# Spreading the sample-state update of an HGRN2 layer over the prompt's chunk loop

## The chip, the cores and the metric

The kernel runs on all 8 cores of one Trainium2 chip. Each core has one prompt of 2048 tokens and 16 of the 128 sample tokens; nothing is exchanged between cores. The metric is the device time in microseconds of the slowest core, lower is better. PE is TensorE, DVE is VectorE, ACT is ScalarE, POOL is GpSimd, SP is SyncE, which here only issues transfers. Every engine works through its own instructions in the order of the program and waits on semaphores.

## The reference, cut to what matters

A trunk of four layers; layers 0 and 2 are HGRN2 (a gated linear recurrence in chunks of 64 tokens), layers 1 and 3 a spatially gated MLP. The change is in the HGRN2 layers only. What they compute for each head:

```python
def step(S, inp):                       # one chunk of the prompt
    qb, kb, vb, gb = inp
    b = jnp.cumsum(gb, axis=1)
    o_inter = jnp.einsum('bthk,bhkv->bthv', qb * jnp.exp(b), S)
    ...
    o = o_inter + jnp.einsum('btsh,bshv->bthv', att, vb)
    S = jnp.exp(b_last)[..., None] * S + jnp.einsum('bshk,bshv->bhkv', k_dec, vb)
    return S, o
...
o = rmsnorm(o, g_norm).reshape(B, L, D_INNER).astype(h.dtype)
return (o * jax.nn.silu(z)) @ w_out, S
```

For a sample there is one token, so that S' = f S + k v^T and o = S'^T q, with its own S (128 x 256 for each of 8 heads) that is read from and written to HBM.

## The kernel before, in words

Tokens are columns. A layer goes over them in two passes of 1024 columns (p = 0 and 1); pass 1 also has the core's 16 sample tokens as a third block of 16 columns. In an HGRN2 layer a pass goes through eight heads. The order of all instructions is written out by hand; a small helper (`k.op`) puts the waits in front of each instruction from the buffers that it reads and writes. Two properties of the helper matter here. A buffer is one object whatever part of it is used. A PSUM buffer that is only read counts as written (`excl`), so that its readers go one after the other.

For one head, `mid` makes q and k tiles (`qf_s2`), the value and gate tiles of the first three token tiles (`vz(0)` to `vz(2)`: eight matmuls of 512 columns into a PSUM bank, a DVE cast of v at L453, an ACT silu of z at L454), transposes k (`trs`, then an ACT copy `kT`), and goes through nine steps. Step s is, in this order:

- `stage_a(s)`, for chunks 2s and 2s+1: PE matmul into `pD[0]`, `pD[1]` (L494), DVE update of the state `Sf` (L496), ACT cast of it to `Sb` (L499); then PE `pAtt` (L500) and a DVE mask (L502);
- `stage_b(s-1)`: three PE matmuls (L514 to L516), an ACT square with sum (L521), a DVE product with the gate (L524);
- `vz(s+3)`, which has work in steps 0 to 4 and, in pass 1, in step 5 (`vz(8)`, the sample block);
- the projections of the next head, `s1(0)` in step 2, `s1(1)` in step 5, and in pass 1 the 16 sample columns `s1(2)` in step 6: PE matmuls (L389), ACT (L393, L394), DVE (L395), POOL, a DVE scan and a DVE reciprocal (L402).

In pass 1 the sample states follow after the nine steps, in a section of their own (L576 to L602). The sample keys are transposed and spread (`Am`, L578), the sample queries too (`Qp`, L581). Then for each of 16 samples: PE matmul k v^T into `pD` (L589), DVE update of the state in place in `ssm` (L590), ACT cast of the new state to `snb` (L592), and two samples later the PE matmul with `Qp` into `pO` (L599), which adds up all 16. `ssm` is four buffers of two samples each; after each pair SP stores the buffer and loads the pair four further on into it. `post_b` and `tail` (norm, transposes) and, after each odd head, the output projection follow. There are 16 such heads: 8 in each of 2 layers, in pass 1 alone.

Of the kernel before, what the change touches and what calls it, by code (L numbers as in the profile page):

```python
# [119 lines left out]
def build(depth_run=4):  # L120
# [34 lines left out]
    with es:  # L155
        k = K(nc, es)
# [171 lines left out]
        def layer_A(i, j, es2):  # L328
            def sb2(name, shape, dt=F32):
                return es2.enter_context(nc.sbuf_tensor(name + "_L%d" % i, shape, dt))  # L330
# [35 lines left out]
            for p in range(2):  # L366
                norm_pass(p, C_NMIX, i)
                def make_head(h):
# [106 lines left out]
                    def mid(nxt):  # L475
                        qf_s2(0)
                        qf_s2(1)
                        vz(0)
# [95 lines left out]
                        if p == 1:
                            k.dma("sp", sp_out[j, h, :, :], Sf[:, h, :], reads=[Sfb[h]])
                            k.op("pe", lambda: nc.tensor.transpose(out=pM[0:16, 0:128], in_=kkS, identity=ident_f), reads=[smb, cbuf], writes=[pMb])  # L576
                            k.op("dve", lambda: nc.vector.tensor_copy(out=kkST[:, :], in_=pM[0:16, 0:128]), reads=[pMb], writes=[kkSTb])
                            k.op("dve", lambda: nc.vector.tensor_tensor(out=Am[:, :, :], in0=kkST[:, :].unsqueeze(1).to_broadcast([16, 16, 128]),  # L578
                                                                       in1=csb[0:16, C_ID:C_ID + 16].unsqueeze(2).to_broadcast([16, 16, 128]),
                                                                       op=ALU.mult), reads=[kkSTb, cbuf], writes=[Amb])  # L580
                            k.op("dve", lambda: nc.vector.tensor_tensor(out=Qp[:, :, :], in0=qS.unsqueeze(2).to_broadcast([128, 16, 16]), in1=id16, op=ALU.mult),  # L581
                                 reads=[smb, cbuf], writes=[Qpb])
                            for b in range(18):
                                if b < 16:
                                    g2, bb = b // 2, b % 2
                                    sm_, smb_ = ssm[g2 % 4], ssmb[g2 % 4]
                                    pd = pD[b % 2][:, 0:256]
                                    pdb = pDb[b % 2]
                                    k.op("pe", lambda b=b, pd=pd: nc.tensor.matmul(pd, lhsT=Am[:, b, :], rhs=vs[:, :], start=True, stop=True), reads=[Amb, vsb], writes=[pdb])  # L589
                                    k.op("dve", lambda b=b, bb=bb, pd=pd, sm_=sm_: nc.vector.scalar_tensor_tensor(out=sm_[:, bb, :], in0=sm_[:, bb, :], scalar=fS[:, b:b + 1], in1=pd, op0=ALU.mult, op1=ALU.add),  # L590
                                         reads=[pdb, smb], writes=[smb_])
                                    k.op("act", lambda b=b, bb=bb, sm_=sm_: nc.scalar.copy(out=snb[b % 3][:, :], in_=sm_[:, bb, :]), reads=[smb_], writes=[snbb[b % 3]])  # L592
                                    if bb == 1:
                                        k.dma("sp", ss_out[j, h, :, g2 * 2:(g2 + 1) * 2, :], sm_[:, :, :], reads=[smb_])
                                        if g2 + 4 < 8:
                                            k.dma("sp", sm_[:, :, :], st_in[j, h, :, (g2 + 4) * 2:(g2 + 5) * 2, :], writes=[smb_])
                                if b >= 2:
                                    b1 = b - 2
                                    k.op("pe", lambda b1=b1: nc.tensor.matmul(pO[0:16, 0:256], lhsT=Qp[:, b1, :], rhs=snb[b1 % 3][:, :], start=(b1 == 0), stop=(b1 == 15)),  # L599
                                         reads=[Qpb, snbb[b1 % 3]], writes=[pOb])  # L600
# [279 lines left out]
```

How the kernel before makes its waits and increments, by code:

```python
    def wait(self, ev):  # L42
        if ev is None:
            return
        if self.seen.get(ev.sem.num, 0) < ev.val:
            self.h.wait_ge(ev.sem, ev.val)
            self.seen[ev.sem.num] = ev.val
# [27 lines left out]
    def op(self, eng, fn, reads=(), writes=()):  # L75
        E = self.E[eng]
        ex = [b for b in reads if b.excl]
        if ex:
            reads = [b for b in reads if not b.excl]
            writes = list(writes) + [b for b in ex if b not in writes]
        self._deps(E, reads, writes)
        ins = fn()
        E.cnt += 1
        assert E.cnt < 60000
        ins.then_inc(E.sem, 1)
        ev = Ev(E.sem, E.cnt)
        for b in reads:
            b.rs[E.sem.num] = ev
        for b in writes:
            b.w = ev
            b.rs = {}
        return ev
# [1 line left out]
    def dma(self, q, out, in_, reads=(), writes=()):  # L94
        E = self.E[q]
        self._deps(E, reads, writes)
        pb = writes[0] if writes else reads[0]
        if pb.dsem is None:
            self.nb += 1
            pb.dsem = self.es.enter_context(self.nc.semaphore("d%d_%s" % (self.nb, pb.name)))
        pb.dcnt += 16
        assert pb.dcnt < 60000
        E.h.dma_start(out=out, in_=in_).then_inc(pb.dsem, 16)
        ev = Ev(pb.dsem, pb.dcnt)
        for b in reads:
            b.rs[pb.dsem.num] = ev
        for b in writes:
            b.w = ev
            b.rs = {}
        if not writes:
            self.stores.append(ev)
        return ev
```

## Time and profile before

| | us |
|---|---|
| runs shown | 5101.27 and 5105.0, median 5103.14 |
| the profiled execution | 5106.74 |
| its span on the slowest core | 5105.7 |
| spans of the 8 cores | 5079.2 to 5105.7 |

| engine | busy us | share of the span |
|---|---|---|
| PE | 3345.9 | 66% |
| DVE | 2583.2 | 51% |
| ACT | 1562.4 | 31% |
| POOL | 318.9 | 6% |

No engine is busy all the time; the engines take turns and wait for each other. A row of the timeline reads: start, duration (of the whole group where it is x2 or x8), engine, line, operation and tiles, and in brackets the idle time of the engine before it with what ended it. PEclk is the granted TensorE clock as a share of 2.4 GHz.

### The profile page before, as it was taken

To read this page: it belongs to the slowest core of one execution; us is meant where nothing else is said; L and a number is where in the kernel's file an instruction comes from. 1 tells how busy PE (TensorE), PEld (TensorE's weight loads), DVE (VectorE), ACT (ScalarE), POOL (GpSimd) and SP (SyncE) were. 2 spreads that over 40 slices of the span, in tenths; PEclk is the share of its full clock that TensorE was granted. 3 is DMA by queue.
4 is the path that set the end of the run, shared out by engine and by line. 5 is a ranking of instruction groups with operands and counts; after the bars stand their busy time and mean duration, and the time that the engine had idled before them with its cause. 6 is when DMAs were issued, how large, how long until landed. Compare 5 with 4: busy or idle time off the path is not lost.

```text
span 5105.7 us, 55831 instructions; the slowest of 8 cores (5079.2 to 5105.7 us)
## 1 busy us (share of the span) xinstructions
PE 3345.9 (66%) x15400; PEld 1409.9 (28%) x15400; DVE 2583.2 (51%) x4536; ACT 1562.4 (31%) x3692; POOL 318.9 (6%) x436
## 2 busy tenths in 40 slices
PE   5665675545556788958756567645555568975886
PEld 1222232212222333323322222212222223432332
DVE  4444564444445366455554555544444455663555
ACT  2333333232232422511333323332222324234123
POOL 1111000000000000000011110100010000000000
PEclk8777787767677899979977778767777689997998
DMA  4111211222121332333111111222212222323221
GB/s 105 34 33 21 39 32 47 55 79 67 46 63 43 60 56 50 61 66 57 38 25 34 34 21 33 44 71 59 55 47 56 72 54 50 67 46 72 50 50 67
DMA packets 77981, 262.72 MB, mean 51 GB/s; under 512 B 8144, under 2 KB 10192, under 8 KB 63056
## 3 DMA queue, kind: packets, MB, share of 16 engines
q0 software_dynamic: 30464, 159.43, 17.3%
q1 hardware_dynamic: 47216, 99.72, 6.1%
q8 instruction: 136, 2.23, 0.2%
q14 instruction: 165, 1.35, 0.1%
HBM read 372.06 MB, written 46.47 MB: 82 GB/s over the span
## 4 chain that ended last, share of the span: by engine, by line
PE 47%; DVE 20%; issue 12%; ACT 9%; DMA 8%; POOL 2%; DVEq 1%; SPq 0%; ACTq 0%; POOLq 0%
PE pB L274 6%; PE pA L274 5%; DMA ss_out<-ssm_L 4%; PE pD L734 4%; DVE hnT L261 4%; PE pM L255 3%; PE pB L449 3%; PE pA L303 2%; DVE T L247 2%; PE pB L672 2%; PE pA L734 2%; PE pA L672 2%; PE pB L734 2%; PE pB L389 2%; DVE Sf_L L496 2%
## 5 line engine op out<-in xcount | busy, mean ns | idle before, releaser
L494 PE MATMUL pD<-vh_L,kT_L 64*128 64x256 bf16 x512 | 107.4, 309 | 469.0 <-DVE Sf_L L496 410.7
L274 PE MATMUL pB<-gT_L,wr 128*128 128x512 bf16 (+1 forms) x1280 | 322.8, 377 | 138.7 <-DVE gT_L L767 42.3
L499 ACT CAST Sb_L<-Sf_L 128x256 bf16<-128x256 f32 x480 | 194.9, 406 | 648.9 <-DVE Sf_L L496 643.5
L255 PE MATMUL pM<-T,csb 128*128 128x512 f32 (+1 forms) x640 | 298.8, 591 | 100.8 <-ACT T L253 97.3
L496 DVE SCALAR_TENSOR_TENSOR Sf_L<-Sf_L,dch_L,pD 128x256 f32<-128x256 f32 x512 | 239.2, 467 | 242.2 <-ACT Sb_L L499 132.7
L274 PE MATMUL pA<-gT_L,wr 128*128 128x512 bf16 (+1 forms) x1280 | 317.3, 371 | 51.0 <-DVE hT L277 44.6
L277 DVE TENSOR_TENSOR hT<-hT,pB 128x512 f32<-128x512 f32 (+1 forms) x320 | 186.7, 584 | 275.6 <-PE pB L274 267.7
L734 PE MATMUL pD<-hnT,wr 128*128 128x512 bf16 (+1 forms) x1280 | 245.3, 342 | 105.2 <-DVE T L740 90.8
L253 ACT ACTIVATE T<-hT 128x512 f32<-128x512 f32 (+1 forms) x320 | 171.7, 547 | 371.4 <-PE pM L255 272.1
L277 DVE TENSOR_TENSOR hT<-hT,pA 128x512 f32<-128x512 f32 (+1 forms) x320 | 186.7, 583 | 155.9 <-PE pA L274 135.3
L590 DVE SCALAR_TENSOR_TENSOR ssm_L<-ssm_L,fS_L,pD 128x256 f32<-128x256 f32 x256 | 118.8, 479 | 244.7 <-DMA ssm_L<-st_in 142.3
L261 DVE SCALAR_TENSOR_TENSOR hnT<-hT,csb,T 128x512 bf16<-128x512 f32 (+1 forms) x320 | 207.3, 648 | 34.2 <-DVE hnT L261 0.9
L247 DVE RECIPROCAL T<-T 128x512 f32<-128x512 f32 (+1 forms) x45 | 123.0, 2733 | 194.3 <-ACT T L246 186.7
L449 PE MATMUL pB<-wr,hnT 128*128 128x512 bf16 x704 | 212.5, 456 | 0.8
L592 ACT CAST snb_L<-ssm_L 128x256 bf16<-128x256 f32 x256 | 103.1, 406 | 336.8 <-DVE ssm_L L590 297.5
L538 PE MATMUL pTr<-cbf,og_L 128*128 128x128 bf16 x512 | 64.7, 306 | 214.9 <-DVE ogs_L L532 86.2
L274 PEld LDWEIGHTS pB<-gT_L,wr 128*128 128x128 bf16 x1280 | 110.5, 105 | 322.1 <-issue 260.5
L738 ACT ACTIVATE T<-pD 128x512 f32<-128x512 f32 (+1 forms) x80 | 41.2, 515 | 510.2 <-PE pD L734 385.3
L494 PEld LDWEIGHTS pD<-vh_L,kT_L 64*128 64x128 bf16 x512 | 33.8, 95 | 591.7 <-issue 591.7
L589 PE MATMUL pD<-vs_L,Am_L 16*128 16x256 bf16 x256 | 92.6, 374 | 157.5 <-DVE ssm_L L590 109.0
L255 PEld LDWEIGHTS pM<-T,csb 128*128 128x128 f32 x640 | 109.7, 211 | 289.0 <-issue 287.6
L389 PE MATMUL pA<-hnT,wr 128*128 128x512 bf16 (+1 forms) x640 | 143.5, 368 | 66.7 <-ACT szs_L L457 24.2
(202 smaller groups left out, 6290.3 us busy)
## 6 DMA issues: line engine op xcount, KB each, us to landing
wr<-WAVZ POOLq DMA_DIRECT2D x32, 1024.0 KB, 11.8
ssm_L<-st_in SPq DMA_DIRECT2D x128, 256.0 KB, 3.2
ss_out<-ssm_L SPq DMA_DIRECT2D x128, 256.0 KB, 3.2
wr<-WBUZ POOLq DMA_DIRECT2D x32, 1024.0 KB, 8.1
wr<-WAQF POOLq DMA_DIRECT2D x32, 512.0 KB, 6.7
wr<-WOA POOLq DMA_DIRECT2D x16, 1024.0 KB, 8.8
wr<-WG POOLq DMA_DIRECT2D x16, 1024.0 KB, 8.9
wr<-WBV POOLq DMA_DIRECT2D x16, 1024.0 KB, 13.8
```

The costliest lines, as they stand in the source:

```text
L247: k.op("dve", lambda: nc.vector.reciprocal(out=out, in_=out), reads=[wbuf], writes=[wbuf])
L253: k.op("act", lambda kt=kt, tb=tb: nc.scalar.activation(out=tb[:, 0:n], in_=hT[:, kt, cb:cb + n], func=AF.Square), reads=[hTb[kt][bi]], wr ...
L255: k.op("pe", lambda kt=kt, tb=tb: nc.tensor.matmul(pM[:, 0:n], lhsT=onesN, rhs=tb[:, 0:n], start=(kt == 0), stop=(kt == 7)), reads=[tbb, c ...
L261: k.op("dve", lambda kt=kt: nc.vector.scalar_tensor_tensor(out=hnT[:, kt, lc:lc + n], in0=hT[:, kt, cb:cb + n], scalar=csb[:, wbase + wi * ...
L274: ins = nc.tensor.matmul(pp[:, 0:n], lhsT=wv[:, a4, m * 128:(m + 1) * 128], rhs=gt[:, a4, lc:lc + n], start=(a4 == 0), stop=(a4 == 3))
L277: k.op("dve", lambda pp=pp, n=n, m=m, cb=cb: nc.vector.tensor_tensor(out=hT[:, m, cb:cb + n], in0=hT[:, m, cb:cb + n], in1=pp[:, 0:n], op= ...
L389: ins = nc.tensor.matmul(pp[:, 0:n], lhsT=W["wv"][:, kt, o:o + 128], rhs=hnT[:, kt, lc:lc + n], start=(kt == 0), stop=(kt == 7))
L449: ins = nc.tensor.matmul(pp[0:M, :], lhsT=hnT[:, kt, lt * 128:lt * 128 + M], rhs=W["wv2"][:, kt, :], start=(kt == 0), stop=(kt == 7))
L496: k.op("dve", lambda c=c, pd=pd: nc.vector.scalar_tensor_tensor(out=Sf[:, h, :], in0=Sf[:, h, :], scalar=dch[:, c:c + 1], in1=pd, op0=ALU. ...
L499: k.op("act", lambda c=c: nc.scalar.copy(out=Sb[:, (c + 1) % NSB, :], in_=Sf[:, h, :]), reads=[Sfb[h]], writes=[Sbb[(c + 1) % NSB]])
L672: ins = nc.tensor.matmul(pp[0:M, :], lhsT=hnT[:, kt, lt * 128:lt * 128 + M], rhs=wv[:, kt, :], start=(kt == 0), stop=(kt == 7))
L734: ins = nc.tensor.matmul(pp[:, 0:n], lhsT=wv[:, kt, o:o + 128], rhs=hnT[:, kt, lc:lc + n], start=(kt == 0), stop=(kt == 7))
```

## The change

The section after the loop goes, and its 16 samples are spread over steps 0 to 7, two in each (`samp`), behind `vz` and ahead of the projections of the next head. The output is taken from the old state: o = S^T (q f) + (q . k) v. So the ACT cast of a sample now reads the old state and comes first, its matmul with `Qp` (now made from q f) adds up in the bank `pTr`, and the DVE update in place comes last. The term (q . k) v needs a product on DVE, a one-column matmul, a scaling (`qk`) and one DVE operation at the end (`osb`). The spreading of keys and queries moves ahead of step 0, and `vz(8)`, whose v the samples need, moves from step 5 to the front of `mid`. `pO` is no longer used by the samples. Stores and loads of the states stay as they were, after each pair.

```diff
                     def mid(nxt):
                         qf_s2(0)
                         qf_s2(1)
+                        if p == 1:
+                            vz(8)
                         vz(0)
...
+                        if p == 1:
+                            pOS = pTr[0:16, 0:512].bitcast(F32)
+                            k.op("pe", lambda: nc.tensor.transpose(out=pM[0:16, 0:128], in_=kkS, identity=ident_f), reads=[smb, cbuf], writes=[pMb])
+                            k.op("dve", lambda: nc.vector.tensor_copy(out=kkST[:, :], in_=pM[0:16, 0:128]), reads=[pMb], writes=[kkSTb])
...
+                            k.op("dve", lambda: nc.vector.tensor_tensor(out=qf16[:, :], in0=qS, in1=fS, op=ALU.mult), reads=[smb], writes=[qf16b])
...
+                            k.op("dve", lambda: nc.vector.tensor_tensor(out=qf16[:, :], in0=qS, in1=kkS, op=ALU.mult), reads=[smb, Qpb], writes=[qf16b])
+                            k.op("pe", lambda: nc.tensor.matmul(pM[0:16, 0:1], lhsT=qf16[:, :], rhs=csb[:, C_ON:C_ON + 1], start=True, stop=True), reads=[qf16b, cbuf], writes=[pMb])
+                            k.op("dve", lambda: nc.vector.tensor_scalar(out=qk[:, 0:1], in0=pM[0:16, 0:1], scalar1=1024.0, scalar2=None, op0=ALU.mult), reads=[pMb], writes=[qkb])
+
+                        def samp(b):
+                            g2, bb = b // 2, b % 2
+                            sm_, smb_ = ssm[g2 % 4], ssmb[g2 % 4]
+                            pd = pD[b % 2][:, 0:256]
+                            pdb = pDb[b % 2]
+                            k.op("act", lambda: nc.scalar.copy(out=snb[b % 3][:, :], in_=sm_[:, bb, :]), reads=[smb_], writes=[snbb[b % 3]])
+                            k.op("pe", lambda: nc.tensor.matmul(pOS, lhsT=Qp[:, b, :], rhs=snb[b % 3][:, :], start=(b == 0), stop=(b == 15)),
+                                 reads=[Qpb, snbb[b % 3]], writes=[pTrb])
+                            k.op("pe", lambda: nc.tensor.matmul(pd, lhsT=Am[:, b, :], rhs=vs[:, :], start=True, stop=True), reads=[Amb, vsb], writes=[pdb])
+                            k.op("dve", lambda: nc.vector.scalar_tensor_tensor(out=sm_[:, bb, :], in0=sm_[:, bb, :], scalar=fS[:, b:b + 1], in1=pd, op0=ALU.mult, op1=ALU.add),
+                                 reads=[pdb, smb], writes=[smb_])
+                            if bb == 1:
+                                k.dma("sp", ss_out[j, h, :, g2 * 2:(g2 + 1) * 2, :], sm_[:, :, :], reads=[smb_])
+                                if g2 + 4 < 8:
+                                    k.dma("sp", sm_[:, :, :], st_in[j, h, :, (g2 + 4) * 2:(g2 + 5) * 2, :], writes=[smb_])
+
                         for step in range(9):
                             if step < 8:
                                 stage_a(step)
                             if 0 <= step - 1 < 8:
                                 stage_b(step - 1)
                             vz(step + 3)
+                            if p == 1 and step < 8:
+                                samp(2 * step)
+                                samp(2 * step + 1)
...
-                            for b in range(18):
-                                if b < 16:
...
-                            post_b(pO[:, 0:256], pOb, szs, szsb, 16, 8)
+                            k.op("dve", lambda: nc.vector.scalar_tensor_tensor(out=osb[:, :], in0=vs[:, :], scalar=qk[:, 0:1], in1=pOS, op0=ALU.mult, op1=ALU.add),
+                                 reads=[vsb, qkb, pTrb], writes=[osbb])
+                            post_b(osb[:, :], osbb, szs, szsb, 16, 8)
```

## Rows read from the trace of the kernel before

**Rows 1.** The chain that ended last, by engine, from the profile's page.

```profile
PE 47%; DVE 20%; issue 12%; ACT 9%; DMA 8%; POOL 2%; DVEq 1%; SPq 0%; ACTq 0%; POOLq 0%
```

**Rows 2.** Windows: L516's last end to the samples' L521; head 1, sum of 16.

```profile
core 5: us, PE busy (x) PEld busy (x) DVE busy (x) ACT busy (x) POOL busy (x), PEclk, DMA share, GB/s
905.04:931.22 26.18, 11.71 (x34) 2.99 (x33) 10.73 (x20) 6.93 (x19) 0.00 (x0) 0.50 0.45 138
...
sum 458.89, PE 187.26 PEld 47.87 DVE 171.84 ACT 110.80 POOL 7.90; mean PE 11.70 PEld 2.99 DVE 10.74 ACT 6.92 POOL 0.49
```

**Rows 3.** Windows: first L496 of step 0 to that of step 7; heads 1, 7, sum.

```profile
857.89:902.07 44.18, 26.90 (x139) 11.47 (x137) 22.86 (x44) 12.66 (x38) 6.99 (x7) 0.86 0.02 2
...
1513.50:1535.09 21.59, 17.82 (x91) 7.67 (x89) 12.17 (x34) 10.22 (x32) 0.54 (x1) 1.00 0.15 26
...
sum 667.83, PE 418.88 PEld 177.91 DVE 343.71 ACT 197.91 POOL 92.68; mean PE 26.18 PEld 11.12 DVE 21.48 ACT 12.37 POOL 5.79
```

**Rows 4.** Timeline, head 0, step 4 and the start of step 5, at 1.2 GHz.

```profile
778.31 0.37 PE L494 MATMUL pD<-vh_L,kT_L 64*128 64x256 bf16 x1 [0.78 <-DVE Sf_L L496]
783.06 0.42 DVE L453 CAST vh_L<-pB 128x256 bf16<-128x256 f32 x1 [0.23 <-PE pB L449]
783.40 0.47 DVE L496 SCALAR_TENSOR_TENSOR Sf_L<-Sf_L,dch_L,pD 128x256 f32<-128x256 f32 x1
783.58 0.39 ACT L454 ACTIVATE szh_L<-pB 128x256 bf16<-128x256 f32 x1 [1.28 <-DVE vh_L L453]
```

**Rows 5.** Timeline, head 1, step 1, at 2.4 GHz.

```profile
860.18 0.48 DVE L496 SCALAR_TENSOR_TENSOR Sf_L<-Sf_L,dch_L,pD 128x256 f32<-128x256 f32 x1
863.12 0.42 DVE L453 CAST vh_L<-pA 128x256 bf16<-128x256 f32 x1
```

**Rows 6.** Timeline, head 0, the sample section, at 1.2 GHz.

```profile
810.50 0.37 PE L589 MATMUL pD<-vs_L,Am_L 16*128 16x256 bf16 x1 [0.52 <-DVE ssm_L L590]
811.02 0.87 DVE L590 SCALAR_TENSOR_TENSOR ssm_L<-ssm_L,fS_L,pD 128x256 f32<-128x256 f32 x2 [0.67 <-PE pD L589]
812.14 0.37 PE L599 MATMUL pO<-snb_L,Qp_L 128*16 128x256 bf16 x1
812.45 0.39 PE L589 MATMUL pD<-vs_L,Am_L 16*128 16x256 bf16 x1
823.26 0.41 ACT L592 CAST snb_L<-ssm_L 128x256 bf16<-128x256 f32 x1 [6.32 <-DVE ssm_L L590]
823.81 0.37 PE L599 MATMUL pO<-snb_L,Qp_L 128*16 128x256 bf16 x1 [0.23 <-ACT snb_L L592]
823.84 0.48 DVE L590 SCALAR_TENSOR_TENSOR ssm_L<-ssm_L,fS_L,pD 128x256 f32<-128x256 f32 x1 [0.78 <-ACT snb_L L592]
824.46 0.37 PE L589 MATMUL pD<-vs_L,Am_L 16*128 16x256 bf16 x1 [0.28 <-DVE ssm_L L590]
824.51 0.41 ACT L592 CAST snb_L<-ssm_L 128x256 bf16<-128x256 f32 x1 [0.85 <-DVE ssm_L L590]
```

**Rows 7.** Timeline, head 0, step 5 with the next head's projection.

```profile
785.69 0.20 ACT L521 ACTIVATION_READ_ACCUMULATOR junk_L<-pO 128x1 f32 x1
787.35 1.89 PE L389 MATMUL pA<-hnT,wr 128*128 128x512 bf16 x8 [1.30 <-ACT szs_L L457]
791.05 0.60 ACT L394 ACTIVATE TA_L<-pB 128x512 f32<-128x512 f32 x1 [1.13 <-PE pB L389]
791.76 0.55 DVE L395 TENSOR_SCALAR TA_L<-TA_L,lbv 128x512 f32<-128x512 f32 x1 [5.03 <-ACT TA_L L394]
798.41 0.38 DVE L496 SCALAR_TENSOR_TENSOR Sf_L<-Sf_L,dch_L,pD 128x256 f32<-128x256 f32 x1
```

**Rows 8.** Timeline, head 0, the spreading of sample keys and queries.

```profile
806.11 0.37 PE L576 MATMUL pM<-csb,kkS_L 128*16 128x128 f32 x1 [1.25 <-DVE og_L L524]
809.18 0.40 DVE L581 TENSOR_TENSOR Qp_L<-qS_L,csb 128x256 bf16<-128x256 f32 x1
```

**Rows 9.** Groups of instructions, L494: count, busy us, mean ns, idle before it.

```profile
L494 PE MATMUL pD<-vh_L,kT_L 64*128 64x256 bf16 x512 | 107.4, 309 | 469.0 <-DVE Sf_L L496 410.7 <-ACT kT_L L486 54.1 <-ACT Sb_L L487 4.0
```

**Rows 10.** The chain that ended last, in order of time: head 0, first store.

```profile
811.57 7.75 DMA ss_out<-ssm_L
```

More of the change, by code:

```diff
@@ L355, in layer_A @@
             Qp = sb2("Qp", [128, 16, 16], BF16); Qpb = k.buf("Qp")
+            qf16 = sb2("qf16", [128, 16]); qf16b = k.buf("qf16")
+            qk = sb2("qk", [16, 4]); qkb = k.buf("qk")
+            osb = sb2("osb", [16, 256]); osbb = k.buf("osb")
             ssm = [sb2("ssm%d" % t, [128, 2, 256]) for t in range(4)]; ssmb = [k.buf("ssm%d" % t) for t in range(4)]
@@ L438, in vz @@
                     def vz(lt):
-                        if lt >= ntile:
+                        if lt >= ntile or (lt == 8 and W.get("vz8")):
                             return
+                        if lt == 8:
+                            W["vz8"] = True
                         M = 128 if lt < 8 else 16
@@ L558, in mid @@
                         W["tail"] = tail
+                        if p == 1:
+                            pOS = pTr[0:16, 0:512].bitcast(F32)
+                            k.op("pe", lambda: nc.tensor.transpose(out=pM[0:16, 0:128], in_=kkS, identity=ident_f), reads=[smb, cbuf], writes=[pMb])
+                            k.op("dve", lambda: nc.vector.tensor_copy(out=kkST[:, :], in_=pM[0:16, 0:128]), reads=[pMb], writes=[kkSTb])
+                            k.op("dve", lambda: nc.vector.tensor_tensor(out=Am[:, :, :], in0=kkST[:, :].unsqueeze(1).to_broadcast([16, 16, 128]),
+                                                                       in1=csb[0:16, C_ID:C_ID + 16].unsqueeze(2).to_broadcast([16, 16, 128]),
+                                                                       op=ALU.mult), reads=[kkSTb, cbuf], writes=[Amb])
+                            k.op("dve", lambda: nc.vector.tensor_tensor(out=qf16[:, :], in0=qS, in1=fS, op=ALU.mult), reads=[smb], writes=[qf16b])
+                            k.op("dve", lambda: nc.vector.tensor_tensor(out=Qp[:, :, :], in0=qf16[:, :].unsqueeze(2).to_broadcast([128, 16, 16]), in1=id16, op=ALU.mult),
+                                 reads=[qf16b, cbuf], writes=[Qpb])
+                            k.op("dve", lambda: nc.vector.tensor_tensor(out=qf16[:, :], in0=qS, in1=kkS, op=ALU.mult), reads=[smb, Qpb], writes=[qf16b])
+                            k.op("pe", lambda: nc.tensor.matmul(pM[0:16, 0:1], lhsT=qf16[:, :], rhs=csb[:, C_ON:C_ON + 1], start=True, stop=True), reads=[qf16b, cbuf], writes=[pMb])
+                            k.op("dve", lambda: nc.vector.tensor_scalar(out=qk[:, 0:1], in0=pM[0:16, 0:1], scalar1=1024.0, scalar2=None, op0=ALU.mult), reads=[pMb], writes=[qkb])
@@ L575, in mid @@
                             k.dma("sp", sp_out[j, h, :, :], Sf[:, h, :], reads=[Sfb[h]])
[L576 to L580, printed above, removed]
@@ L581, in mid @@
-                            k.op("dve", lambda: nc.vector.tensor_tensor(out=Qp[:, :, :], in0=qS.unsqueeze(2).to_broadcast([128, 16, 16]), in1=id16, op=ALU.mult),
-                                 reads=[smb, cbuf], writes=[Qpb])
-                            for b in range(18):
-                                if b < 16:
[L585 to L600, printed above, removed]
```

## Prediction

> **What bounds the kernel now.** I read the chain that ended last first. PE leads it with 47%, but DVE, ACT and transfers are in it too [rows 1]: the engines hand work to each other, and what counts in a stage is the length of that hand-over, not how busy an engine is. Next I looked at the windows of the part that goes. From the last matmul of `stage_b(7)` to the samples' square there are 16 stretches of 26 to 32 us, 458.9 us in all, 9% of the span. PE is busy 11.7 us of 28.7 in them, DVE 10.7 [rows 2]. The chain in time shows why: the first store of a pair takes 7.75 us to land [rows 10], and the load into the same buffer stands behind it on SP. So this section is bound by transfers in its second half, and all its engines have room. The room is the reason to expect a gain. The third view decides what it costs to use the chunk loop instead: from the state update of step 0 to that of step 7 the loop takes 44.2 us a head with the next head's projections, 21.6 in the last head, 667.8 in all 16 [rows 3]. A step of it, read in order of time, hides PE behind DVE: PE runs about a step ahead, and the `vh` cast is followed by the next state update 0.34 us later [rows 4].
>
> **What goes.** All of the 458.9 us [rows 2], and 3.0 us a head between the state update of step 7 and the start of that section (902.07 to 905.04 [rows 2, 3]) are replaced. Before: 667.8 + 47.5 + 458.9 = 1174.2 us in 16 heads. What follows builds the same stretch anew.
>
> **A step with its two samples.** In the new order the sample's ACT cast stands behind the silu of `vz`, its `Qp` matmul behind all the matmuls of the step, and the next step's `pD` behind that on PE. PE, which now runs ahead, has to stop there until ACT delivers, and with it everything queued behind: the other sample matmul, the next step's `pD` and, in steps 2 and 5, the projections. A second wait comes from the buffer: both samples of a pair lie in one `ssm` buffer, and the helper knows only whole buffers, so the ACT cast of the second waits for the DVE update of the first. The sample section has that wait already, with the roles turned: its DVE update waits for ACT [rows 6].
>
> The links, from start to start: `vh` cast to silu 0.52, silu 0.39 [rows 4], ACT cast to `Qp` matmul 0.55, that to the `pD` matmul behind it 0.31, that to the DVE update 0.52, update to the second ACT cast 0.67 [rows 6]. Once more 0.55 + 0.31 + 0.52, and the second update starts 0.52 + 0.39 + 0.55 + 0.31 + 0.52 + 0.67 + 0.55 + 0.31 + 0.52 = 4.34 us after the `vh` cast. The next state update follows 0.39 behind it on DVE (two updates take 0.87 [rows 6]): 4.7 us after the cast, where it was 0.34.
>
> At 2.4 GHz the cast comes 2.94 us after the step's state update [rows 5]. A step with `vz` then takes 2.94 + 4.7 = 7.7 us instead of 3.3. At 1.2 GHz PE no longer runs ahead: the second `pD` matmul is free 4.34 + 0.48 + 0.14 (DVE to PE [rows 6]) = 4.96 after the cast, and from it to the next cast it is 4.75 [rows 4], so 9.7 us.
>
> Step by step, a head of 2.4 GHz: step 0 has no `stage_b`, cast at about 2.1, 6.8 us. Steps 1, 3 and 4: 7.7 each. Step 2: the last sample matmul is out 2.94 + 3.81 (the links up to it) = 6.75, the projections start 0.31 later, and from there 3.70 to the tanh, 0.71 to L395 and 6.65 to the next state update (scan, POOL and reciprocal) [rows 7]: 18.1. Step 5 has no `vz` any more: the first sample's cast follows the square, 2.49 after the state update [rows 4, 7], the last matmul is out at 5.4, the projections at 5.7, next state update at 16.8. Before, it took 783.40 to 798.41, 15.0 [rows 4, 7]; there `vz(8)` stood in the way. Step 6: 2.49 + 2.91 + 0.52 + 0.39 = 6.3, and about 1.2 for the next head's sample columns, an estimate: 7.5. Together 72.2 instead of 44.2. The last head of each layer has no projections: 6.8 + 4 x 7.7 + 2 x 6.3 = 50. In 14 and 2 heads that is 1111 us.
>
> At 1.2 GHz: step 0 8.5 (cast about 3.8 after its state update), steps 1 and 4 9.7, step 3 stays at 7.7, since PE does its `vz` during the reciprocal of step 2. Step 2 gets 22 (cast 2.0 later, and 1.8 for the two projections, whose 16 matmuls take 1.89 a half at 2.4 GHz [rows 7] and twice that at 1.2; I take half of the difference), step 5 18.6, step 6 7.6: 83.8, and 60 in the last heads: 1293 us.
>
> **The rest of a head.** After step 7's state update the last sample matmul is out at 5.4; `stage_b(7)` follows it, then its square and product, `osb` and the samples' square: 8.1 us, 130 in 16 heads. The spreading of keys and queries took 3.47 us to the end of `Qp` [rows 8]; with the new small operations, about 0.9 by their neighbours, it now stands ahead of step 0's state update on DVE, and its one-column matmul ahead of step 0's `pD` on PE. Cover is the wait for the ACT copy `kT`, 54.1 us in 30 times, 1.8 each [rows 9]. So 2.5 a head, 40 in all; between nothing, if the cover were longer, and 4.4 (70) if it is gone. `vz(8)` at the front is 1.9 us [rows 7] of PE ahead of the transposes that `kT` waits for; in the first head of each layer PE waits there for DVE anyway, so 14 x 1.9 = 27, between 0 and 14 x 3.8 = 53. Its removal from step 5 is in the sum of that step.
>
> The transfers cost nothing in the new order: a pair buffer is stored at the end of its step and needed again four steps, at least 28 us, later; the worst landing was 7.75 [rows 10]. SP waits for that landing ahead of the load, and queued behind are only the next pair's store, the store of the final state and the next head's loads. Without that cover it would be four waits of some 3 us a head.
>
> **The sum.** At 2.4 GHz throughout: 1111 + 130 + 40 + 27 = 1308, that is 133 us more than 1174. At 1.2 GHz: 1293 + 130 + 40 + 27 = 1490, 315 more. The trace has no such loop. Its nearest rows are the loop of head 1 with 0.86 granted and that of head 7 with 1.00 [rows 3], where long `vz` bursts stand close together, and the sample section with 0.50 [rows 2], where PE does pairs of short matmuls with a wait behind each. The new step has the waits of the second after every burst of the first, and a pause of nearly 3 us before step 0. I take two thirds of the way to the low end: 133 + 0.67 x 182 = 255.
>
> The Trainium skill, "TensorE: Matmul & The Clock Gate", section "A second HAM failure mode: psum-queue depth-cycling", tells of a kernel whose TensorE pauses briefly between groups of matmuls so often that its clock goes to and fro. That speaks against this change; by it alone the sum would be the middle of the two ends, 224 us, and without it the low one, 133. No run here shows this pattern yet.
>
> Profiled execution: 5106.74 + 255 = 5362; the median of the runs shown is 3.6 below that execution, so 5358, rounded 5355.
>
> **The rivals.** (a) The loop stays at 2.4 GHz: 5103 + 133 = 5236. For it: the projections of steps 2 and 5 are long bursts. Against: step 4 of head 0 runs at 1.2 GHz even now [rows 4].
> (b) The stalls absorb the samples: the seven microseconds of reciprocal in steps 2 and 5 leave PE and ACT idle [rows 7], and if the sample work of steps 2, 3 and 5 falls there, 4.4 + 4.4 + 1.8 = 10.6 to 16 us a head go from the sum, 148 to 230 us: about 5165. Against: the samples stand ahead of the projections in every queue, so that they delay the stall rather than fill it.
> (c) Faster: DVE and ACT have gaps in each step, and the samples fill them. A step then grows by two DVE updates, 0.96 us, 8 x 16 x 0.96 = 123, and with 40 + 27 + 16 x 1.5 for the tail the 459 us shrink by 245: 4858. It decides when the ACT cast of a sample is done before PE comes to its matmul; then PE keeps its lead. In the sample section PE mostly came first [rows 6], and there ACT had nothing else to do.
> (d) That the change doesn't take the transfers off the path: then four waits a head come on top, 16 x 4 x 3 = 190 us, 5545. Only if landings take as long as four steps.
>
> **How the numbers follow.** Two per cent, 102 us, is about what a measurement of this kernel can tell from no change; it puts the lines at 5001 and 5205. Chances: forecast (5245 to 5445) 0.61, (a) 0.15, (b) 0.13, (c) 0.10, (d) 0.01. Slower by over 2%: 0.61 + two thirds of (a) + 0.01 and a little of (b), 0.73. Faster: most of (c), 0.08. The rest, 0.19, is within. The range goes from 5165, which takes in (a) and the hidden setup and `vz(8)` (5236 - 67), to 5445, the low clock with both at their upper ends (5418 + 30).
>
> **What the changed profile would show.** The next state update over 4 us after the `vh` cast; PE idle ahead of the `Qp` matmul with the ACT cast as releaser, and that cast, in the second of a pair, idle for the DVE update; step 2 at 18 to 22 us; a granted clock in the loops below 0.76; no wait for `st_in`. I am wrong if the step with samples takes under 6 us, which would need the ACT cast to come ahead of the silu's wait, or if the loop is granted over 0.8.

## The result, and the profile after

The changed kernel is slower: 5338.31 us in the median of 11 runs against 5109.92 in 10 runs of the kernel before. Both medians hold executions in which the cores of one die ran at a lower clock; without those the ratio is **1.0439 (95%: 1.0425 to 1.0452)**, some 224 us. The profiled execution took 5327.34, its span is 5326.2, 220.5 longer than the span before.

The chain of the changed kernel, by engine, against [rows 1]: the share of transfers went from 8% to 3%, and PE took it.

```profile
PE 52%; DVE 20%; issue 12%; ACT 9%; DMA 3%; POOL 2%; DVEq 1%; ACTq 0%; SPq 0%; POOLq 0%
```

Then the windows of the loop of pass 1, from step 0's state update to step 7's, in the columns of [rows 3]: head 1, the last head of the first layer, and the sum of 16.

```profile
870.97:951.98 81.01, 44.17 (x158) 16.03 (x157) 29.50 (x56) 17.51 (x51) 6.74 (x7) 0.67 0.10 33
...
1608.11:1664.67 56.56, 34.82 (x106) 11.86 (x104) 18.91 (x46) 14.75 (x45) 0.54 (x1) 0.59 0.25 65
...
sum 1230.93, PE 675.32 PEld 244.59 DVE 451.16 ACT 274.97 POOL 91.17; mean PE 42.21 PEld 15.29 DVE 28.20 ACT 17.19 POOL 5.70
```

A head's loop took 44.2 us and takes 81.0, the last one's took 21.6 and takes 56.6, and the granted clock fell from 0.86 and 1.00 to 0.67 and 0.59. No engine is full: of 76.9 us on average PE is busy 42.2 and DVE 28.2. The columns give the account:

| stretch | before | after | difference |
|---|---|---|---|
| 16 loops | 667.8 | 1230.9 | +563.1 |
| step 7's state update to the samples' square | 47.5 + 458.9 | 110.5 | -395.8 |
| tail's first transposes to the next head's first state update, 14 heads | 361.4 | 406.4 | +45.0 |
| rest (two first heads and all else) | | | +8.2 |
| span | 5105.7 | 5326.2 | +220.5 |

The last part, sum of 16 windows of the changed kernel:

```profile
sum 110.54, PE 42.46 PEld 11.37 DVE 52.91 ACT 31.52 POOL 17.64; mean PE 2.65 PEld 0.71 DVE 3.31 ACT 1.97 POOL 1.10
```

Where the loop's time lies is told by one step. The timeline of the changed kernel, head 1, step 1, to be read beside [rows 4, 5]:

```profile
878.72 0.47 DVE L503 SCALAR_TENSOR_TENSOR Sf_L<-Sf_L,dch_L,pD 128x256 f32<-128x256 f32 x1
...
879.97 3.62 PE L454 MATMUL pB<-wr,hnT 128*128 128x512 bf16 x8
...
883.70 0.42 DVE L458 CAST vh_L<-pB 128x256 bf16<-128x256 f32 x1 [1.96 <-PE pB L454]
884.21 0.39 ACT L459 ACTIVATE szh_L<-pB 128x256 bf16<-128x256 f32 x1 [3.01 <-DVE vh_L L458]
884.49 0.40 ACT L585 CAST snb_L<-ssm_L 128x256 bf16<-128x256 f32 x1
885.04 0.27 PE L586 MATMUL pTr<-snb_L,Qp_L 128*16 128x256 bf16 x1 [1.45 <-ACT snb_L L585]
885.30 0.26 PE L588 MATMUL pD<-vs_L,Am_L 16*128 16x256 bf16 x1
885.67 0.48 DVE L589 SCALAR_TENSOR_TENSOR ssm_L<-ssm_L,fS_L,pD 128x256 f32<-128x256 f32 x1 [1.55 <-PE pD L588]
886.30 0.41 ACT L585 CAST snb_L<-ssm_L 128x256 bf16<-128x256 f32 x1 [1.41 <-DVE ssm_L L589]
886.85 0.27 PE L586 MATMUL pTr<-snb_L,Qp_L 128*16 128x256 bf16 x1 [1.28 <-ACT snb_L L585]
887.05 0.28 PE L588 MATMUL pD<-vs_L,Am_L 16*128 16x256 bf16 x1
887.43 0.48 DVE L589 SCALAR_TENSOR_TENSOR ssm_L<-ssm_L,fS_L,pD 128x256 f32<-128x256 f32 x1 [1.28 <-PE pD L588]
887.83 0.47 DVE L503 SCALAR_TENSOR_TENSOR Sf_L<-Sf_L,dch_L,pD 128x256 f32<-128x256 f32 x1
888.06 0.37 PE L501 MATMUL pD<-vh_L,kT_L 64*128 64x256 bf16 x1 [0.52 <-DVE ssm_L L589]
```

Read the brackets down from the `vh` cast at 883.70. PE waits 1.45 us for ACT's first cast, DVE 1.55 for PE, ACT 1.41 for DVE's update, PE 1.28 for ACT's second cast, DVE 1.28 for PE: at any moment one engine works. The next state update comes 4.13 us behind the `vh` cast, where [rows 4] had 0.34. Over the whole kernel the wait of PE has one row among the groups of instructions (idle just before it, at the end):

```profile
L586 PE MATMUL pTr<-snb_L,Qp_L 128*16 128x256 bf16 x256 | 87.4, 341 | 566.6 <-ACT snb_L L585 566.6
```

These 566.6 us are not the 563.1 of the loops, though they lie close. 28 of the 256 waits, 8.9 to 9.9 us long and 260 us together, fall into the stalls of the reciprocal behind the projections of steps 2 and 5, where PE stood idle before the change as well. In the loops PE's busy time rose from 418.9 to 675.3 us, by the samples' matmuls and by the lower clock, and the time without it from 248.9 to 555.6.

In the list of waits ACT's second casts waited for DVE's update 189.1 us in 128 times. No wait for `st_in` is left; before, DVE waited for it 142.3 us in 63 times.

### The profile page after: what moved, and what is told of

Its sections match the earlier page's. It is cut to its first block, busy times and chain, and to the rows that moved or that the text cites. A ratio compares the mean times of both kernels' runs of the same rounds, so it can differ in the third digit from the quotient of the medians.

```text
span 5326.2 us, 55247 instructions; the slowest of 8 cores (5313.7 to 5326.2 us)
## 1 busy us (share of the span) xinstructions
PE 3470.7 (65%) x15432; PEld 1446.3 (27%) x15432; DVE 2607.8 (49%) x4600; ACT 1554.1 (29%) x3692; POOL 319.5 (6%) x436
## 4 chain that ended last, share of the span: by engine, by line
PE 52%; DVE 20%; issue 12%; ACT 9%; DMA 3%; POOL 2%; DVEq 1%; ACTq 0%; SPq 0%; POOLq 0%
PE pB L274 5%; PE pA L274 5%; PE pD L751 4%; DVE hnT L261 4%; PE pA L454 4%; PE pB L454 3%; PE pA L392 3%; PE pM L255 3%; DVE T L247 2%; PE pA L303 2%; PE pB L689 2%; PE pB L392 2%; PE pA L751 2%; PE pA L689 2%; PE pB L751 2%
## 5 line engine op out<-in xcount | busy, mean ns | idle before, releaser
L586 PE MATMUL pTr<-snb_L,Qp_L 128*16 128x256 bf16 x256 | 87.4, 341 | 566.6 <-ACT snb_L L585 566.6
L501 PE MATMUL pD<-vh_L,kT_L 64*128 64x256 bf16 x512 | 129.0, 329 | 269.1 <-DVE Sf_L L503 209.6
L454 PE MATMUL pA<-wr,hnT 128*128 128x512 bf16 x704 | 244.8, 511 | 0.0
L454 PE MATMUL pB<-wr,hnT 128*128 128x512 bf16 (+1 forms) x704 | 221.9, 472 | 7.4 <-DVE hT L277 3.7
L392 PE MATMUL pA<-hnT,wr 128*128 128x512 bf16 (+1 forms) x640 | 186.0, 448 | 41.8 <-DVE hnT L261 21.8
L586 PEld LDWEIGHTS pTr<-snb_L,Qp_L 128*16 128x16 bf16 x256 | 22.2, 87 | 668.1 <-issue 668.1
```

The costliest lines, as they stand in the source:

```text
L392: ins = nc.tensor.matmul(pp[:, 0:n], lhsT=W["wv"][:, kt, o:o + 128], rhs=hnT[:, kt, lc:lc + n], start=(kt == 0), stop=(kt == 7))
L454: ins = nc.tensor.matmul(pp[0:M, :], lhsT=hnT[:, kt, lt * 128:lt * 128 + M], rhs=W["wv2"][:, kt, :], start=(kt == 0), stop=(kt == 7))
```

## The experiments

Before them I had one theory and three rivals for the loop's 563 us. **Theory**: the order. In every step PE is brought to a stop ahead of the `Qp` matmul until ACT delivers, twice, and the pair's buffer puts DVE's update between the two casts; the low clock follows from the stops. **Rival 1**: the added work, 32 small matmuls, 16 casts and 16 updates in each head, is more than the loop has room for, wherever it stands. **Rival 2**: the output from the old state is what costs; the old formula would have been better. **Rival 3**: the clock is the cause and not a consequence. All ratios below are to the kernel before, run on the same chip, with 95% intervals; those of e2, e3 and e5 rest on two executions each, the others on three to six.

**e1: a buffer object for each sample.** The changed kernel, same instructions in the same order; only the second cast no longer waits for the first update.

```diff
-ssmb = [k.buf("ssm%d" % t) for t in range(4)]
+ssmb = [[k.buf("ssm%d_%d" % (t, u)) for u in range(2)] for t in range(4)]
...
-    sm_, smb_ = ssm[g2 % 4], ssmb[g2 % 4]
+    sm_, smb2_ = ssm[g2 % 4], ssmb[g2 % 4]
+    smb_ = smb2_[bb]
```

> The changed kernel, with one buffer object for each sample in place of one for each pair; the same instructions in the same order. Theory (PE's waits for ACT set the step): the second cast follows the first at once, and the second DVE update of a step starts some 0.6 us after the first instead of 1.9, so 1.3 us go from each of 8 steps in 16 heads, 166 us: 5165 (5120 to 5210). Rival 1 (the added work itself, on DVE, ACT and PE, wherever it waits): no instruction goes, so 5330 within 20.

Ratio 1.0098 (1.0078 to 1.0118), profiled 5162.67: 165 us less than the changed kernel. The timeline shows the two casts and the two updates side by side (x2), the windows a loop sum lower by 166.6 (1230.9 to 1064.4):

```profile
862.84 0.70 ACT L586 CAST snb_L<-ssm_L 128x256 bf16<-128x256 f32 x2
...
863.97 0.90 DVE L590 SCALAR_TENSOR_TENSOR ssm_L<-ssm_L,fS_L,pD 128x256 f32<-128x256 f32 x2 [1.50 <-PE pD L589]
```

```profile
858.50:928.03 69.53, 41.24 (x159) 15.52 (x157) 29.64 (x57) 16.67 (x51) 6.89 (x7) 0.70 0.11 39
...
sum 1064.36, PE 643.66 PEld 239.77 DVE 453.32 ACT 262.99 POOL 91.92; mean PE 40.23 PEld 14.99 DVE 28.33 ACT 16.44 POOL 5.75
```

So the second wait of the forecast, that of the shared buffer, costs 3.4% by itself.

**e2: both casts at the head of the step.** The changed kernel with its pair buffers, but ACT makes the two casts ahead of `stage_a`, into a ring of four.

```diff
 for step in range(9):
+    if p == 1 and step < 8:
+        cast(2 * step)
+        cast(2 * step + 1)
     if step < 8:
         stage_a(step)
```

> The changed kernel, with the two ACT casts of a step issued ahead of that step's stage_a instead of behind its silu; the casts' buffer has four tiles instead of three. Theory: PE finds the cast done, no longer stops ahead of the Qp matmul, both casts are ahead of both updates so the pair wait goes too; the next state update follows the vh cast by about 1.5 us instead of 4.2, a vz step takes 4.4 us at 2.4 GHz and 6.1 at 1.2, and the time is 4810 to 4940, faster than the kernel before. Rival 1 (the added work itself): 5330. Rival 2 (the low clock is a cause of its own, from the short sample matmuls, and stays at 0.65): 4940 to 5000.

Ratio 0.9625 (0.9602 to 0.9648), profiled 4914.79. The same instructions in another order of ACT's queue turn 4.4% slower into 3.75% faster. The group of the `Qp` matmul, whose idle time was 566.6:

```profile
L589 PE MATMUL pTr<-snb_L,Qp_L 128*16 128x256 bf16 x256 | 84.0, 328 | 6.0 <-ACT snb_L L582 6.0
```

The idle time did not all go: where the reciprocal stalls the loop, PE now waits at the next matmul in line, and the loops' time without PE fell from 555.6 to 275.1 us. A step in the last head of the first layer, where nothing else is in the way (timeline):

```profile
1430.75 0.48 DVE L503 SCALAR_TENSOR_TENSOR Sf_L<-Sf_L,dch_L,pD 128x256 f32<-128x256 f32 x1
...
1433.68 0.41 DVE L458 CAST vh_L<-pB 128x256 bf16<-128x256 f32 x1
...
1434.63 0.27 PE L501 MATMUL pD<-vh_L,kT_L 64*128 64x256 bf16 x1 [0.34 <-DVE ssm_L L592]
1434.66 0.48 DVE L592 SCALAR_TENSOR_TENSOR ssm_L<-ssm_L,fS_L,pD 128x256 f32<-128x256 f32 x1 [0.17 <-DVE ssm_L L592]
1435.06 0.47 DVE L503 SCALAR_TENSOR_TENSOR Sf_L<-Sf_L,dch_L,pD 128x256 f32<-128x256 f32 x1
```

From cast to next state update it is 1.38 us, about the old 0.34 and two DVE updates, and the step takes 4.3. That is rival (c) of the prediction, made true by its own condition: the cast is done before PE comes to its matmul. The windows:

```profile
845.23:900.47 55.24, 36.62 (x157) 14.07 (x155) 29.12 (x57) 16.79 (x51) 7.05 (x7) 0.76 0.14 48
...
sum 834.33, PE 559.18 PEld 215.39 DVE 442.55 ACT 263.45 POOL 93.08; mean PE 34.95 PEld 13.46 DVE 27.66 ACT 16.47 POOL 5.82
```

Rival 1 falls: the work is all there, and the loop is 397 us shorter. DVE, with nearly the same busy time, shows that it had the room. e2 takes both waits away and e1 the second alone; what lies between them, 230 us of the loops (1064.4 to 834.3), belongs to the first wait, with its part of the clock.

**e3: filler matmuls into the waits.** To weigh the clock: the changed kernel with 8 matmuls of 384 columns ahead of the first `Qp` matmul of a step and 5 ahead of the second, results unused. Waits and order stay.

```diff
+def fill():
+    for r in range(8 - 3 * bb):
+        ins = nc.tensor.matmul(pAtt[:, 128:512], lhsT=hnT[:, r, 0:128], rhs=hnT[:, r, 0:384], start=True, stop=True)
+    return ins
+k.op("pe", fill, reads=[hnTb[0]], writes=[pAttb])
 k.op("pe", lambda: nc.tensor.matmul(pOS, lhsT=Qp[:, b, :], rhs=snb[b % 3][:, :], ...
```

> The changed kernel with matmuls added that compute nothing used, in the two waits of PE in each step: 8 of 384 columns ahead of the first Qp matmul, 5 ahead of the second, into unused columns of pAtt. They fill 1.3 and 0.8 us at 2.4 GHz, where the waits are about 1.45 and 1.25. Theory (waits set the step, and the clock, low because of them, adds about half of the loss): the granted clock of the loops rises from 0.65 to over 0.85 and the time falls by up to 120 us, to 5210 to 5300, although work is added. If the clock stays low, the added matmuls are longer than the waits by 1.5 us a step, 190 us: about 5520. Rival (the clock is only a symptom and costs nothing, since PE waits anyway): 5330 or above at a higher clock.

Ratio 1.0305 (1.0281 to 1.033), profiled 5261.22: with 104 more matmuls a head it is 66 us faster than without. Windows of its loops:

```profile
870.64:945.05 74.41, 53.14 (x250) 22.64 (x248) 29.22 (x56) 17.47 (x51) 6.75 (x7) 0.83 0.10 36
...
4159.23:4208.38 49.15, 40.01 (x197) 17.88 (x195) 18.65 (x47) 14.71 (x45) 0.00 (x0) 0.94 0.16 55
...
sum 1130.27, PE 813.65 PEld 350.79 DVE 446.63 ACT 274.37 POOL 91.31; mean PE 50.85 PEld 21.92 DVE 27.91 ACT 17.15 POOL 5.71
```

The clock rose to between 0.82 and 0.88 in the heads with projections and to 0.89 and 0.94 in the two last heads (I had expected over 0.85 throughout), a step with `vz` went from about 9.1 to 7.0 us, and the loops got 100.7 us shorter. That figure is net: step 6, which has no `vz`, grew under the fillers by 27 us over the 16 heads, and 33 us more went in the last part, where the fillers have nothing to hide behind (143.5 against 110.5). So the clock's share of the 563 is some 100 to 130 us. e2 says much the same in another way: for the same instructions PE is busy 559.2 us in its loops instead of 675.3, which is 116 less. With a clock close to that of the loops before (0.76 to 0.87, and 1.00 in the last heads) the loops of e3 are still 462 us longer: rival 3 is a part of it, not the cause.

**e4: the old formula in the loop.** The kernel before, with its 16 samples moved into the steps as they were: `pD`, update, cast of the new state, and the `Qp` matmul two samples later. No `qk`, no `osb`.

```diff
 vz(step + 3)
+if p == 1:
+    samp(2 * step)
+    samp(2 * step + 1)
...
+if b >= 2:
+    b1 = b - 2
+    k.op("pe", lambda: nc.tensor.matmul(pOS, lhsT=Qp[:, b1, :], rhs=snb[b1 % 3][:, :], start=(b1 == 0), stop=(b1 == 15)),
```

> The samples spread over the chunk loop in the changed kernel's places, but with the output taken from the new state as before: pD matmul, DVE update, ACT cast, and the Qp matmul two samples later (two more matmuls after step 7); no osb, no (q . k) term. PE then waits for no cast of its own step. Theory (where PE waits decides, not the formula): faster than before, 4900 to 5080; a step still has the pair wait, now on DVE, 1.2 us. Rival (the reformulated output is what makes the spreading possible, since here update, cast and matmul follow each other): 5330 or more.

Ratio 0.9655 (0.9636 to 0.9674), profiled 4935.99, loops 877.2 in sum. PE's wait ahead of the `Qp` matmul is 14.6 us in all:

```profile
L592 PE MATMUL pTr<-snb_L,Qp_L 128*16 128x256 bf16 x256 | 88.5, 346 | 14.6 <-ACT snb_L L585 14.4
```

Neither formula is what costs, so rival 2 falls as well: with the cast in time both come out within 0.3% of each other. The old formula gets there by its lag of two samples, a whole step; the new one lost that lag when the cast came ahead of its own matmul.

**e5: what the old section waited for.** The kernel before, without transfers inside the section; the loads of samples 8 to 15 are left out, so that those states are wrong and the second half works on the first half's buffers.

```diff
-if bb == 1:
-    k.dma("sp", ss_out[j, h, :, g2 * 2:(g2 + 1) * 2, :], sm_[:, :, :], reads=[smb_])
-    if g2 + 4 < 8:
-        k.dma("sp", sm_[:, :, :], st_in[j, h, :, (g2 + 4) * 2:(g2 + 5) * 2, :], writes=[smb_])
...
+for g2 in range(8):
+    k.dma("sp", ss_out[j, h, :, g2 * 2:(g2 + 1) * 2, :], ssm[g2 % 4][:, :, :], reads=[ssmb[g2 % 4]])
```

> The kernel before, with its sample section but without transfers inside it: the loads of samples 8 to 15 are left out (these samples then work on stale states), and the eight stores come behind the section. It prices the old section without its waits for transfers. Theory (the second half of the section waits for store and load landings): 16 samples at 1.64 us a pair, 13 us, and 6 us at both ends, 19 us instead of 28.7 in each head; 16 x 9.7 = 155 us off, 4950 (4930 to 4985). Rival (the hand-over between engines sets the section): no change, 5105.

Ratio 0.9725 (0.9659 to 0.9792), 140 us of 5105; profiled 4999.99. The section, in the windows of [rows 2]:

```profile
900.84:920.10 19.26, 11.42 (x34) 3.01 (x33) 10.39 (x20) 6.86 (x18) 0.00 (x0) 0.50 0.27 78
...
sum 311.33, PE 182.85 PEld 48.10 DVE 166.47 ACT 109.69 POOL 7.94; mean PE 11.43 PEld 3.01 DVE 10.40 ACT 6.86 POOL 0.50
```

458.9 fell to 311.3: 148 us of the old section were waits for transfers. (The profiled span is only 107 us shorter; the stages that the edit does not touch took 50 us longer in this execution.) Not all of the 311 is the hand-over of the samples. In head 1 it is 14.7 of 19.3 us, from their first matmul to the square:

```profile
905.38 0.58 PE L589 MATMUL pD<-vs_L,Am_L 16*128 16x256 bf16 x2 [2.92 <-DVE Am_L L578]
...
920.10 0.37 ACT L521 ACTIVATE junk_L<-pO 16x256 bf16<-16x256 f32 x1 [0.61 <-PE pO L595]
```

The rest is the end of `stage_b(7)` and the spreading. So about three quarters of the 311 are the hand-over between three engines that the change then put into the loop.

**e6 and e7: the front of a head.** e6 is e2 with the spreading of keys and queries ahead of `vz(0)`, through `pAtt` in place of `pM`, and the `qk` product in step 1. e7 is e6 with `vz(8)` behind the transposes of k.

```diff
 vz(8)
+k.op("pe", lambda: nc.tensor.transpose(out=pAtt[0:16, 0:128], in_=kkS, identity=ident_f), reads=[smb, cbuf], writes=[pAttb])
...
 vz(0)
...
+if p == 1 and step == 1:
+    k.op("dve", lambda: nc.vector.tensor_tensor(out=qf16[:, :], in0=qS, in1=kkS, op=ALU.mult), ...
+    k.op("pe", lambda: nc.tensor.matmul(pM[0:16, 0:1], lhsT=qf16[:, :], rhs=csb[:, C_ON:C_ON + 1], ...
```

> The run with the casts ahead, and the spreading of sample keys and queries moved ahead of vz(0), through pAtt instead of pM; the (q . k) product in step 1. Theory (the spreading stood 2.4 us ahead of step 0 on DVE and PE): DVE has that room while PE makes vz(0) to vz(2), so 2.4 us a head go, 38 us: 4875 (4860 to 4890) where the run it is built on took 4915. Rival (the vh casts of mid are late instead): 4915.

> The run with casts ahead and spreading ahead, and vz(8) moved from the front of mid to behind the transposes, where PE waits for the ACT copy kT. Theory (vz(8) at the front costs 1.9 us in 14 heads, less some 0.4 that it overhangs the copy): 20 us less than the run before it in this list, 4855 (4840 to 4870). Rival (PE is not what mid waits for): no change.

e6: 0.9557 (0.953 to 0.9585), profiled 4885.88. From the tail's transposes to the next state update 14 heads take 386.6 instead of 423.8 in e2, a gain of 37; the loops gave 8 back on the profiled core, because step 1 grew to 6.0 to 8.2 us: over the 16 heads step 0 won 18 us and step 1 lost 30. Its timeline names a wait of the same kind as the change's own, PE behind a DVE product that was just issued:

```profile
852.09 0.19 PE L604 MATMUL pM<-csb,qf_L 128*16 128x1 f32 x2 [1.36 <-DVE qf_L L603]
```

e7: 0.9617 (0.9567 to 0.9667), profiled 4912.08. My expectation of 20 us less is not met: the loops grew by 22 (842.2 to 864.4; over the eight cores 820 to 844 in e6 and 857 to 864 in e7), step 0 from about 3.4 to between 3.3 and 5.4. In 14 heads the stretch from the tail to the transposes of k fell from 348.5 to 325.3 us, but the one from there to the first state update grew from 38.1 to 56.0, and steps 0 and 1 by 19 over all heads. So `vz(8)` costs its time at either place. The intervals of e6 and e7 overlap; moving `vz(8)` back gains nothing.

**e8 and e9: the old formula with all of it.** e8 is e4 with a buffer object for each sample (e1), the spreading at the front (e6) and `vz(8)` behind the transposes (e7); e9 is e8 with `vz(8)` at the front again.

```diff
 if p == 1:
+    vz(8)
     k.op("pe", lambda: nc.tensor.transpose(out=pAtt[0:16, 0:128], in_=kkS, identity=ident_f), reads=[smb, cbuf], writes=[pAttb])
...
-if p == 1:
-    vz(8)
```

> The run with the old formula spread over the loop, with one buffer object for each sample, the spreading ahead of vz(0) and vz(8) behind the transposes. Theory: the pair wait on DVE goes, about 0.75 us a step (96 us), and some 35 us of the fixed cost: 4800 (4770 to 4850) where the run it is built on took 4930. Rival (DVE is not what its steps wait for): 4895, the fixed cost alone.

> The last run of the old formula (one buffer object for each sample, the spreading ahead of vz(0)), with vz(8) back at the front of mid instead of behind the transposes. Behind the transposes it made step 0 longer by what it saved ahead of it. Theory (vz(8) costs its 1.9 us of PE at either place, since the copy kT covers little of it): the same as that run, ratio 0.945 to 0.952 to the kernel before. Rival (the late place did save something): 20 us slower, ratio 0.954.

e8: 0.9498 (0.946 to 0.9535), at the upper end of what I had expected; its profiled execution, 4877.38, lies above it. e9: **0.9463 (0.941 to 0.9516)**, lowest time 4821.17. Against e8 the 14 stretches from the tail to the next state update grew by 15 us (373.4 to 388.6), and the loops shrank by 22 (801.9 to 780.1): no clear difference, as expected. The loops of e9:

```profile
839.90:890.64 50.74, 31.78 (x157) 13.05 (x155) 28.41 (x57) 18.09 (x51) 7.06 (x7) 0.83 0.17 56
...
sum 780.14, PE 500.48 PEld 203.00 DVE 433.61 ACT 282.67 POOL 93.07; mean PE 31.28 PEld 12.69 DVE 27.10 ACT 17.67 POOL 5.82
```

**e10: the `qk` matmul where nobody waits for its product.** e6 with the DVE product at the front of the head and the matmul in step 8.

```diff
+k.op("dve", lambda: nc.vector.tensor_tensor(out=qf16[:, :], in0=qS, in1=kkS, op=ALU.mult), reads=[smb, Qpb], writes=[qf16b])
 vz(0)
...
-if p == 1 and step == 1:
-    k.op("dve", ...
-    k.op("pe", lambda: nc.tensor.matmul(pM[0:16, 0:1], ...
+if p == 1 and step == 8:
+    k.op("pe", lambda: nc.tensor.matmul(pAtt[0:16, 0:1], ...
```

> The run with casts ahead and the spreading ahead of vz(0), with the (q . k) product made at the front and its one-column matmul at step 8 instead of step 1. In step 1 that matmul waits on PE for a DVE product that stands behind the step's own DVE work, and the step went from 4.3 to 5.8 up to 6.0 to 8.2 us. Theory (PE's wait for DVE there): step 1 back to 4.3 to 5.8, some 1.7 us in 16 heads, 27 us less than with it in step 1: ratio 0.949 to 0.953. Rival (step 1 is longer for another reason, the clock after mid): 0.956, as with it in step 1.

0.9482 (0.9379 to 0.9585), lowest 4824.27, profiled 4826.64 against 4885.88 for e6. Step 1 is back at 4.31 us and the clock of head 1 rose to 0.87. I had expected 27 us; step 1 alone won 45 over the 16 heads (113.9 to 69.2), and the other steps 23:

```profile
840.16:890.38 50.22, 31.07 (x157) 12.92 (x156) 28.88 (x57) 17.08 (x52) 7.06 (x7) 0.87 0.15 53
...
sum 774.47, PE 492.29 PEld 202.07 DVE 439.96 ACT 267.77 POOL 93.06; mean PE 30.77 PEld 12.63 DVE 27.50 ACT 16.74 POOL 5.82
```

Both formulas thus end at 5% faster than before; the intervals of e9 and e10 do not tell them apart. The ratio's interval of e10 also overlaps that of e6, so the 59 us between their profiled executions stand on the windows: the loops are 67.7 us shorter (over the eight cores 772 to 775 against 820 to 844).

## Why the prediction was right, point by point

The direction, the size and the mechanism held; 5327 was measured in the profiled execution and 5362 forecast for it. The terms:

| term | forecast | measured |
|---|---|---|
| loops | 1111 to 1293, taken 1232 | 1230.9 |
| last part of a head, 16 times | 130 | 110.5 |
| spreading | 40 (0 to 70) | 33.4 in 14 heads |
| `vz(8)` at the front | 27 (0 to 53) | 11.6 in 14 heads |
| all else outside the loops | 0 | 8.2 |
| sum | +255 | +220.5 |

**The step with its samples.** The two waits are there where they were placed, and e1 and e2 show them to be the cause. The chain from the `vh` cast to the next state update, forecast 4.7, took 4.13: I had taken the 0.52 from a `pD` matmul to DVE's update from [rows 6], and here the same link took 0.37 and 0.38 (885.30 to 885.67, 887.05 to 887.43); the link between the two matmuls was 0.20 to 0.26 instead of 0.31, and the first ACT cast came 0.28 behind the silu instead of 0.39. Step by step, a head with projections measured 7.1 to 8.1 in step 0 (6.8 to 8.5 forecast), 8.5 to 9.5 in steps 1 and 4 (7.7 to 9.7), 7.3 to 7.6 in step 3 (7.7), 21.2 to 22.1 in step 2 (18.1 to 22), 18.1 to 18.8 in step 5 (16.8 to 18.6), 7.05 in step 6 (7.5 to 7.6).

**The clock between the ends.** Two thirds of the way to 1.2 GHz met the loop's sum to 2 us, which is partly luck: the links were shorter than forecast and the clock of the last heads, 0.59, lower than I had it in mind. Windows of 2 us show how such a mean comes about (changed kernel, last head of the first layer, around step 3):

```profile
1634.10:1636.10 2.00, 2.00 (x8) 1.00 (x9) 0.86 (x3) 0.99 (x4) 0.00 (x0) 0.50 0.35 131
1636.10:1638.10 2.00, 2.00 (x7) 0.60 (x4) 0.42 (x1) 0.19 (x2) 0.00 (x0) 0.50 0.34 116
1638.10:1640.10 2.00, 0.57 (x2) 0.01 (x1) 0.43 (x1) 0.68 (x2) 0.00 (x0) 0.86 0.04 15
1640.10:1642.10 2.00, 0.70 (x4) 0.27 (x4) 0.48 (x1) 0.41 (x1) 0.00 (x0) 1.00 0.00 0
1642.10:1644.10 2.00, 1.59 (x8) 0.75 (x8) 0.87 (x2) 0.41 (x1) 0.00 (x0) 0.50 0.06 24
```

The burst of `vz` runs at 0.50. The full clock is granted at the end of it and in the stops behind it, when PE has little to do, and is gone when the next step's matmuls come. It goes like this in three of the five steps with `vz` of this head; in the other two, and in the steps without `vz`, it stays at 0.50. e3 gives the size: 100.7 us of the loops, net, by a rise from 0.67 to 0.83 in head 1 and from 0.59 to 0.89 and 0.94 in the last heads, and its 1130 lie close to the 1111 that I had worked out for 2.4 GHz throughout. The Trainium skill, "TensorE: Matmul & The Clock Gate", section "A second HAM failure mode: psum-queue depth-cycling", tells of a kernel whose clock swings between its two levels because of brief pauses between groups of matmuls, at a cost in throughput. The trace agrees: the rows above swing between 0.50 and 1.00, in a loop where no stop of PE is longer than 1.47 us. By that rule alone the prediction had 224 us, and 220.5 came, but that nearness is chance: the loops, which the rule is about, took 1230.9 where the middle of the two ends is 1202, and the sum came down by the last part and the front. e2 and e3 show that the larger share of the loops' growth was the waiting itself.

**Last part and front.** The last part was over-sized, 8.1 us a head against 6.9: its chain has the same links as above and they were taken too long. For the front the windows of 14 heads can be cut at the first transposes of k. Ahead of them stand the tail's transposes, in every second head the output projection, and `vz`; here they are for the kernel before, the changed kernel and e2:

```profile
sum 322.79, PE 244.50 PEld 109.93 DVE 114.64 ACT 97.29 POOL 6.54; mean PE 17.46 PEld 7.85 DVE 8.19 ACT 6.95 POOL 0.47
sum 334.40, PE 253.14 PEld 112.89 DVE 120.81 ACT 108.46 POOL 6.55; mean PE 18.08 PEld 8.06 DVE 8.63 ACT 7.75 POOL 0.47
sum 352.32, PE 269.99 PEld 117.67 DVE 120.81 ACT 108.46 POOL 6.55; mean PE 19.28 PEld 8.41 DVE 8.63 ACT 7.75 POOL 0.47
```

Behind them, to the first state update, the kernel before takes 38.6 us, the changed one 72.0 and e2 71.5. So the spreading with its small operations costs 33.4 us in 14 heads, 2.4 each, where 2.5 was forecast. `vz(8)` costs 11.6, 0.8 each, where 1.9 was forecast: it was taken at one clock, but the changed kernel was granted more in this stretch (head 1: 0.70 against 0.60 before), which hides a part. In e2, with the same instructions there at 0.64, the stretch takes 29.5 us more than before, close to the 27 of the forecast.

**Transfers.** They went off the path, as forecast: 3% of the chain is left and no wait for `st_in`. The margin was narrower than I had it: stores landed in up to 13.5 us instead of 7.75, still well under the 28 us of four steps. e5 gives what this could bring by itself, 140 us; the change gained it and paid it back in the loop.

**The rivals and the range.** (a) and (b) would have needed the clock or the stalls to take the samples' waits; the clock fell (e3, with most of it back, took 5261 where (a) had 5236), and step 2 grew by some 8 us, since the projections stand behind the samples in the queue of PE, as argued. (c) was priced at 4858 with the condition that the cast is done before PE comes to its matmul; e2, which meets this condition, took 4915, and e9 and e10, where the front is cleaned up as well, 4826 and 4827. (d) did not occur. The upper end of the range is added up too low: both front terms at their upper ends add 30 and 26 to the 5418, which gives 5474 and not 5445. The measured time lies under both.

What stays open: between the tail and the next head's state update e2 takes 17 us more than the changed kernel (423.8 against 406.4). By the windows above it is PE's own time ahead of the transposes of k, 270.0 us instead of 253.1 for the same instructions at a lower granted clock. Why the clock was lower there, no run shows.

## What to carry to other kernels

When work is spread into a pipelined loop, the question is not whether the engines have gaps but whether an in-order engine that runs ahead must now stop inside a step for something produced in the same step: put the producer (here a 0.4 us cast) at the head of the step (e2), where it took the same instructions from 4.4% slower to 3.75% faster, or let the consumer lag a step (e4). Give each half of a buffer that is used separately its own dependency object; the shared one cost 3.4% in the order of the change. Before moving a section, see what in it was waiting for transfers (148 us here) and what was hand-over (most of the other 311): here the first went when the section was spread, and the second came along until the order broke it.
